# A two-block transformer on one core: own-group compressed scores, one convolution chunk on VectorE, and unread products on TensorE

**Profile.** How to read it: one execution, slowest core, us unless ns; L and a number is a source line. 1 busy time by engine, 2 the same in 40 slices (tenths; PEclk the granted TensorE clock), 3 DMA queues, 4 the chain that set the end, 5 groups by cost and what they waited for, 6 DMA issues and landing times.

```text
span 1819.1 us, 29989 instructions
## 1 busy us (share of the span) xinstructions
PE 1700.5 (93%) x11719; PEld 1564.4 (86%) x11719; DVE 1135.2 (62%) x1646; ACT 821.7 (45%) x1236; POOL 37.8 (2%) x65
## 2 busy tenths in 40 slices
PE   7969999998999999999988789998999989789998
PEld 7947799997878999999987589997999989689997
DVE  4777566655756666766563366666656655666665
ACT  4466454335645433543352454334434354754333
POOL 0000000000000000000003110000000000000000
PEclk9979999999999999999999989999999999889999
DMA  7610255453425655454536345454445445045454
GB/s 272 207 60 1 70 178 201 175 182 128 141 71 199 227 208 204 154 208 173 187 140 195 106 162 208 173 191 166 174 175 201 177 137 185 3 139 208 173 194 152
DMA packets 56366, 295.88 MB, mean 163 GB/s; under 512 B 6640, under 2 KB 7024, under 8 KB 33776
## 3 DMA queue, kind: packets, MB, share of 16 engines
q1 hardware_dynamic: 52224, 281.33, 43.1%
q0 software_dynamic: 4080, 13.70, 2.5%
HBM read 292.77 MB, written 2.23 MB: 162 GB/s over the span
## 4 chain that ended last, share of the span: by engine, by line
PE 87%; DVE 6%; ACT 5%; issue 1%; DMA 1%; POOL 0%; DVEq 0%; SPq 0%; ACTq 0%; POOLq 0%
PE bank L880 18%; PE bank L882 18%; PE bank L881 18%; PE bank L1069 9%; PE bank L1038 3%; PE bank L1040 3%; PE bank L1042 3%; PE bank L899 2%; PE bank L1272 2%; PE bank L1127 1%; PE bank L1085 1%; PE bank L1107 1%; ACT att L597 1%; ACT whi L440 1%; DVE x L1510 1%
## 5 line engine op out<-in xcount | busy, mean ns | idle before, releaser
L880 PE MATMUL bank<-hthi,whi 128*128 128x256 f32 x2144 | 608.2, 284 | 0.0
L882 PE MATMUL bank<-hthi,wlo 128*128 128x256 f32 x2144 | 607.3, 283 | 0.0
L881 PE MATMUL bank<-htlo,whi 128*128 128x256 f32 x2144 | 607.3, 283 | 0.0
L1365 DVE TENSOR_TENSOR wlo<-raw,whi 128x2048 fp32r<-128x2048 f32 x175 | 401.1, 2292 | 103.1 <-ACT whi L440 103.1
L880 PEld LDWEIGHTS bank<-hthi,whi 128*128 128x128 f32 x2144 | 411.8, 192 | 6.7 <-issue 2.1
L881 PEld LDWEIGHTS bank<-htlo,whi 128*128 128x128 f32 x2144 | 411.8, 192 | 4.7
L882 PEld LDWEIGHTS bank<-hthi,wlo 128*128 128x128 f32 x2144 | 411.8, 192 | 0.0
L440 ACT ACTIVATE whi<-raw 128x2048 fp32r<-128x2048 f32 x175 | 334.0, 1908 | 38.7 <-PE bank L882 27.3
L523 ACT ACTIVATE tr<-tr 128x256 f32<-128x256 f32 x132 | 55.2, 418 | 641.8 <-DVE tr L1454 641.8
L1454 DVE TENSOR_TENSOR tr<-bank,rb 128x512 f32<-128x512 f32 x132 | 91.2, 691 | 225.6 <-PE bank L882 225.4
L1371 DVE TENSOR_TENSOR wlo<-raw,whi 128x1024 fp32r<-128x1024 f32 x174 | 212.2, 1219 | 28.4 <-ACT whi L448 28.2
(11 more groups left out here) (250 smaller groups left out, 1999.7 us busy)
## 6 DMA issues: line engine op xcount, KB each, us to landing
raw<-in_stream SPq DMA_DIRECT2D x176, 1024.0 KB, 5.5
raw<-in_stream SPq DMA_DIRECT2D x176, 512.0 KB, 3.6
wide<-in_wide POOLq DMA_DIRECT2D x7, 512.0 KB, 4.3
tr<-in_taps POOLq DMA_DIRECT2D x6, 512.0 KB, 3.6
xn<-gated POOLq DMA_DIRECT2D x12, 142.0 KB, 4.0
proj<-gated POOLq DMA_DIRECT2D x12, 142.0 KB, 3.1
gated<-proj POOLq DMA_DIRECT2D x8, 144.0 KB, 3.1
extra<-gated POOLq DMA_DIRECT2D x8, 142.0 KB, 3.4
```

The source lines that it names most:

```text
L880: nc.tensor.matmul(out, whi_, mhi, start=start, stop=False)
L881: nc.tensor.matmul(out, whi_, mlo, start=False, stop=False)
L882: return nc.tensor.matmul(out, wlo_, mhi, start=False, stop=stop)
L1365: V.tensor_tensor(wlo[:, s, 0:UA], raw[:, s, 0:UA], whi[:, s, 0:UA].bitcast(F32), ALU.subtract)\
```

**Starting point.**

| what | before |
|---|---|
| median of three runs | 1826.09 us (1823.67 to 1826.11) |
| profiled execution, its own time | 1820.93 us |
| span of the profile, mean granted clock | 1819.1 us, 0.97 |
| busy: PE / PEld / DVE / ACT | 93% / 86% / 62% / 45% |
| chain that ended last, by engine | PE 87%, DVE 6%, ACT 5% |
| TensorE's waits for `x` (L1510), total, times, longest | 28.7 us, 10, 4.5 us |
| for `htlo` in front of the products of a stage (L1436) | 16.5 us, 7, 5.6 us |
| for `htlo` of the convolution's LayerNorm (L1897) | 6.9 us, once |
| for the first stacked chunk of the convolution (`gated`) | 5.3 us, once |
| for a later one ("issue", at L1272) | 1.8 us, once |
| for the differential attention's end (L1935) | 4.2 us, once |
| for its probabilities (L1610) | 3.4 us, 6, 1.0 us |

**Reference program.**

```python
def compress(a, pe, w1, b1, w2):                 # 15 blocks of 32 tokens, for each of 4 groups
    blk = a[:, cmp_idx] + pe[:, None, :]
    blk = jnp.swapaxes(blk, 2, 3).reshape(B, n_cmp, G, CMP_BLOCK * DH)
    return jax.nn.gelu(blk @ w1 + b1) @ w2
...
s_c = einsum('bqghd,bjgd->bghqj', qb, k_cmp) * scale - slopes * (tf[:, None] - cmp_mid)
p_c = masked_softmax(s_c, cmp_end <= t[:, None])           # 16 heads, 4 heads to a group
o_c = einsum('bghqj,bjgd->bqghd', p_c, v_cmp)
o = gb[..., 0:1] * o_c + gb[..., 1:2] * o_s + gb[..., 2:3] * o_w
...
# convolution module: pointwise + GLU, 31 taps for each of 1024 channels, LayerNorm, SiLU, pointwise
u = h @ w_pw1 + b_pw1
u = u[..., :D_MODEL] * jax.nn.sigmoid(u[..., D_MODEL:])
c = conv_general_dilated(u, w_dw[:, None, :], padding=[(15, 15)], feature_group_count=D_MODEL) + b_dw
c = jax.nn.silu(_layernorm(c, ln_g, ln_b))
return c @ w_pw2 + b_pw2
```

**Change tried.** Compressed scores hold 15 keys to a head, those of its own group. The four heads of a group lie side by side, so that one transpose takes a group; the values come as `vz`, four copies for each group in which only the rows of one head aren't zero. Half of the transposes of the selected and windowed keys move into the item loop (behind item 4), and the transposes of the compressed probabilities move behind the first two items' scores. The conversion of one weight unit moves into the loop too. The first chunk of the convolution goes to VectorE (31 multiply-adds of 128 x 256, five after each of six later chunks); TensorE convolves seven chunks, three behind. Unread products are added: 18 and 10 around the first transposes of the five stages that follow a half-FFN's or a mixer's norm, 40 after the sums of the LayerNorm, 24 at the head and 24 at the end of the differential attention.

```diff
-BEHIND = 2
+BY_DVE = 1
+AHEAD = 5
+BEHIND = 3
...
+        vz = xn[0:GJ, 1, :].rearrange("p (g h n) -> p g h n", g=G1, h=HPG)
-        sc_cmp = [att[:, 0:H1 * GJ], proj[:, NT * IN_W:NT * IN_W + H1 * GJ]]
+        sc_cmp = [att[:, 0:H1 * NCMP], proj[:, NT * IN_W:NT * IN_W + H1 * NCMP]]
...  TensorE
-            def busy(cnt):
+            def busy(cnt, of=hthi, out=gub[1]):
                 for _ in range(cnt):
-                    nc.tensor.matmul(gub[1][:, 0:T], hthi[:, 0, 0:P], hthi[:, 1, :], start=True, stop=True)
+                    nc.tensor.matmul(out[:, 0:T], of[:, 0, 0:P], of[:, 1, :], start=True, stop=True)
...  operand_ahead; x_operand passes spare=(18, 10) if m in AFTER_POST
+                busy(spare[0], hidhi)
                 one(0)
                 one(1)
+                busy(spare[1], hidhi)
...  attention
                 scores(0)
                 scores(1)
+                busy(spare, hidhi)
+                if entry is not None:
+                    entry()
                 for i in range(cnt + 2):
...
-                        nc.tensor.matmul(out, vcmp[:, :], pct[t][:, h, :], start=True, stop=False)
+                        nc.tensor.matmul(out, vz[:, h // HPG, h % HPG, :], pct[t][:, h // HPG, :], start=True, stop=False)
...  the first attention's entry
             for t in range(NT):
                 for c in range(H1 // 2):
-                    at = (c % 4) * 2 * GJ
-                    ins = nc.tensor.matmul(acc[2 - 2 * t + c // 4][:, at:at + 2 * GJ], qT[:, c, t * P:(t + 1) * P],
-                                           kcz[:, :, :].rearrange("p m n -> p (m n)"), start=True, stop=True)
+                    own_group = slice(c // 2 * NCMP, (c // 2 + 1) * NCMP)
+                    ins = nc.tensor.matmul(acc[2 + t][:, 2 * c * NCMP:2 * (c + 1) * NCMP], qT[:, c, t * P:(t + 1) * P],
+                                           kcz[:, :, own_group], start=True, stop=True)
...
-            rounds("k1", 4, P, lambda q: [(P, P, kd[:, t, g, :, :].rearrange("p d n -> p (d n)"))
-                                          for g in (2 * q, 2 * q + 1) for t in range(NT)])
-            for t in range(NT):
-                pe.wait_ge(ev[f"cp{t}"], 1)
-                rounds(f"pc{t}", 4, P, lambda q: [(GJ, P, pr_cmp[t][:, (4 * q + j) * GJ:(4 * q + j + 1) * GJ])
-                                                  for j in range(4)])
-            taken("pc1", 4)
-            attention("nsa")
+            keys(k1_round(0))
+            keys(k1_round(1))
+            taken("k1", 2)
+            attention("nsa", entry=compressed, besides={K1_ITEM: more_keys})
...  the convolution
-                    if q % 2 and q // 2 >= BEHIND:
+                    if q % 2 and q // 2 - BEHIND >= BY_DVE:
                         convolve(q // 2 - BEHIND)
...
+            busy(40, hidhi)
             step(U_PW2, ready=lambda k: pe.wait_ge(ev["conv_lo"], k // 2 + 1) if k % 2 == 0 else None)
...  the differential attention
-            attention("diff")
+            attention("diff", 24)
+            busy(24, hidhi, acc[3])
...  VectorE, after each gated chunk
+                        if BY_DVE <= c < 7:
+                            conv_taps((c - BY_DVE) * AHEAD, (c - BY_DVE + 1) * AHEAD)
+            conv_taps((7 - BY_DVE) * AHEAD, TAPS, ready=ev["conv_early"])
```

More of the change, by code:

```diff
@@ L50 @@
 FC = FF // P
+HPG = H1 // G1
 TAPS = 31
@@ L178, with k1_round, item_round @@
 AFTER_POST = (5, 6, 7, 8, 9)
+K1_GROUPS = [(0, 1), (4, 5), (2, 3), (6, 7)]
+K1_ITEM = 4
+def k1_round(r):
+    return RD["k1"] + r if r < 2 else RD["nsa"] + K1_ITEM + r - 2
+def item_round(kind, i):
+    return RD[kind] + i + (2 if kind == "nsa" and i >= K1_ITEM else 0)
 def item_blocks(kind, i):
@@ L400, in _ @@
                         pool.wait_ge(s_useb, U_F2 + 2 + 2 * c)
[L401 removed]
+                        if c >= BY_DVE:
+                            pool.dma_start(tap_w[c].rearrange("p g q n -> p (g q n)"), taps_d[c]).then_inc(s_tap, 16)
                 if n == 3:
[L403 removed]
+                    for c in range(BY_DVE, 8):
+                        n_ = c - BY_DVE
                         pool.wait_ge(s_glu, c + 1)
                         pool.dma_start(gated[c], conv_u[:, c, :]).then_inc(s_gtd, 16)
[L406 removed]
+                        if n_ == 0:
                             pool.wait_ge(s_std, RSTD["n5"] + 1)
[L408 to L410 removed]
+                        if n_ >= SLOTS:
+                            pool.wait_ge(s_dw, n_ - SLOTS + 1)
+                        pool.wait_ge(s_gtd, 16 * (n_ + 1))
                         for j in range(STACK):
[L412 removed]
+                            pool.dma_start(stacked[n_ % SLOTS][j * GROUP:(j + 1) * GROUP, :, 0:UPITCH - STACK],
                                            gated[c].rearrange("(g p) n -> p g n", g=STACK)[:, :, j:j + UPITCH - STACK])\
[L414 removed]
+                                .then_inc(s_stk[n_ % SLOTS], 16)
                     pool.wait_ge(s_evd, plan[U_PW2 + 2][3])
@@ L563, in post_mixer, with attention @@
                 sqrt(f"post{k}", 2, D, EPS)
-            def attention(kind):
+            def attention(kind, besides={}):
                 base, cnt = ITEM0[kind], NITEM[kind]
@@ L657, in _ @@
             sqrt_table()
-            hi_a(U_CMP + 3)
             act.wait_ge(ev["w2_done"], 1)
@@ L661, in _ @@
             sqrt("kcmp", 1, DH, EPS)
+            for h in range(HPG):
+                ins = nc.scalar.activation(vz[:, :, h, :], gub[1][0:GJ, 0:G1 * DH].rearrange("p (g n) -> p g n", g=G1),
+                                           ACT.Copy, scale=cols[0:GJ, CO["pick"] + h:CO["pick"] + h + 1])
+            ins.then_inc(ev["vz_ready"], 1)
             r = RD["kcmp"]
@@ L681, in k1_copy, with more_keys @@
                 ins.then_inc(s_tf[rr % 2], 1)
-            k1_copy(0)
             for t in range(NT):
+                k1_copy(t)
                 act.wait_ge(ev[f"cm{t}"], 1)
                 nc.scalar.activation(pr_cmp[t], sc_cmp[t], ACT.Exp).then_inc(ev[f"ce{t}"], 1)
-                k1_copy(t + 1)
-            k1_copy(3)
             for t in range(NT):
[L691 to L696, removed]
-            attention("nsa")
+                r = RD[f"pc{t}"]
+                act.wait_ge(s_tr, r + 1)
+                nc.scalar.activation(pct[t], tp[r % 2][0:GJ, :].rearrange("p (g n) -> p g n", g=G1), ACT.Copy)\
+                    .then_inc(s_tf[r % 2], 1)
+            def more_keys():
+                k1_copy(2)
+                k1_copy(3)
+            attention("nsa", {K1_ITEM: more_keys, 8: lambda: hi_a(U_OUT)})
             for u in range(U_OUT, U_OUT + 3):
@@ L907, in operand, with operand_ahead @@
                        lambda q: [(P, P, src(t, 2 * q + j)) for j in range(min(2, nchunks - 2 * q)) for t in range(NT)])
-            def operand_ahead(name, src, there):
+            def operand_ahead(name, src, there, spare=(0, 0)):
                 def one(q):
@@ L933, in there @@
                         pe.wait_ge(s_x, 4 * m - 2 + q) if m else pe.wait_ge(s_ldx, 16)
-                return operand_ahead(name, lambda t, c: x[:, t, c * P:(c + 1) * P], there)
+                return operand_ahead(name, lambda t, c: x[:, t, c * P:(c + 1) * P], there,
+                                     (18, 10) if m in AFTER_POST else (0, 0))
             def norm_rows(name, m):
@@ L1071, in down_prev, with attention @@
                 ins.then_inc(s_useb, 1)
-            def attention(kind):
+            def attention(kind, spare=0, entry=None, besides={}):
                 base, cnt = ITEM0[kind], NITEM[kind]
@@ L1149, in attention @@
                         transposes(i - 1)
+                    if i in besides:
+                        besides[i]()
                     if i >= 2:
@@ L1190, in _, with q1_rounds @@
             rounds("hx", 1, GJ, lambda q: [(P, GJ, hx[:, j * P:(j + 1) * P]) for j in range(4)])
+            def q1_rounds(first):
+                rounds("q1", 2, P, lambda q: [(P, P, p1[:, t, c * P:(c + 1) * P])
+                                              for c in (2 * (first + q), 2 * (first + q) + 1) for t in range(NT)], first)
             pe.wait_ge(ev["qn_ready"], 1)
-            rounds("q1", 4, P, lambda q: [(P, P, p1[:, t, c * P:(c + 1) * P]) for c in (2 * q, 2 * q + 1) for t in range(NT)])
+            q1_rounds(0)
             pe.wait_ge(ev["gelu_ready"], 1)
-            for v in range(2):
+            w2 = cols[:, CO["w2"]:CO["w2"] + 4 * DH].rearrange("p (a n) -> p a n", a=4)
+            for half in range(2):
+                nc.tensor.matmul(gub[0][0:GJ, 0:DH], hid_k[:, half, :], w2[:, half, :], start=half == 0, stop=half == 1)
+            for g in range(G1):
                 for half in range(2):
-                    ins = nc.tensor.matmul(gub[0][0:GJ, v * DH:(v + 1) * DH], att[:, 720 + (2 * v + half) * GJ:720 + (2 * v + half + 1) * GJ],
-                                           cols[:, CO["w2"] + (2 * v + half) * DH:CO["w2"] + (2 * v + half + 1) * DH],
```

(104 more changed lines are left out.)

65 lines of the change are left out of this document (36 added, 29 removed).

**Estimate beforehand.** TensorE was taken to set the end almost everywhere, by waiting or by a lower clock after waits. First attention 10, convolution 10, products behind norms 6 and the rest 1 sum to 27 us, hence 1800 us, between 1789 and 1812.

**Effect.** Run time went down by 1.5%.

The changed kernel takes 1798.17 us (median of four runs, 1791.44 to 1804.19); the kernel before took 1824.88 us (median of four, 1820.52 to 1826.11). The ratio is 0.9845 with a 95% interval of 0.9824 to 0.9866, a gain of 26.7 us by the medians. The profiled execution of after took 1791.44 us, its span is 1789.6 us and its mean granted clock 0.987 (before 1819.1 us and 0.970), so the two profiles are 29.5 us apart. A profile is one execution: that of after is the fastest of its four, and that of before (1820.93 us) lies 4.2 us under the median of fifteen executions of the same kernel, 1825.12 us. So what two traces show and what the medians show can differ by several microseconds, without the traces saying where.

The account below looks back on a forecast made before the run.

Parts of the forecast that it names:

- the slow stretches of five stages: Stages behind a norm: 6 us at a clock of 0.62 lose some 2.3 us each, about 12, counted half.
- the second wait of such a stage: Stages behind a norm: a second wait behind the first transposes, where no product stands, so half the saving was counted.
- The convolution: Convolution stage: about 10 us saved, by one chunk less on TensorE and waits of 5.3 and 1.8 us removed.
- the lost term: Convolution: VectorE's 31 taps fit only tightly beside the weight stream's remainders, so about 1 us was subtracted.
- The first attention: First attention, where the compressed branch runs alone before the item loop: about 10 us saved.
- fewer columns: First attention's compressed scores: 120 columns become 30 but 32 instructions remain, so 2 of 6.33 us are saved.
- The passes of VectorE and ScalarE: First attention's compressed branch: passes over 960 elements become 240, saving 4 to 5 us on the path.
- The quarter of the transposes: First attention: transposes of the compressed probabilities, 5.41 us for 28, fall to a quarter, saving 4 to 5 us.
- The loop with what was moved into it: First attention's item loop: the key transposes moved into it come back there, costing about 2 us.
- The LayerNorm's 40 products: LayerNorm: the 40 unread products fit into its 6.9 us wait and may give 1 to 2 us.
- The 24 products at the end of the differential attention: End of the differential attention: 24 unread products fit into a 4.2 us wait and give 1 us.
- The 24 at its head: Head of the differential attention: 2.9 us of products before a wait of at most 1.0; 1 lost, since ScalarE paces.

**Why the prediction came out close, and which steps missed.**

The sum, 27 us, met the measured 26.7 because errors of both signs cancel.

The main cause of the gain is TensorE's clock behind the waits for a norm. With the 18 and 10 unread products alone, in five stages, the kernel took 1812.4 us instead of 1825.1; without the ten, the otherwise complete change took 1808.2 instead of 1798.2. In the kernel before, the granted clock was 0.50 up to 1277 us behind such a wait, and the work from the third round of transposes to the fourth took 3.45 us; with the products alone the clock was 1.00 and it took 1.90. The prediction reckoned about 12 us for the slow stretches of five stages, and halved them to 6, on the ground that no product stands in the second wait of such a stage. That step was wrong. The two transpose rounds of the code run together as soon as the first wait ends, the ten follow them, and the second wait belongs to the third round: the ten stand in it. The five stages gained 10.2 us in the trace, and 9.8 with the products alone. The ten are needed for it: with the 18 alone the second wait was 2.48 us of idleness, the clock fell as before, and the five stages were 0.5 us slower than before. Whether the ten would do without the 18 wasn't run.

The Trainium skill, TensorE: Matmul & The Clock Gate, section "What's actually happening", gives the gate two settings, 1.2 and 2.4 GHz. The traces agree: the granted clock is 0.50 or 1.00 where it doesn't change within a stretch, as on either side of 1277 us in the kernel before.

The convolution was put at 10 us: a chunk of 3.6 us less on TensorE, a wait of 5.3 us for a transfer and a later one of 1.8 us gone, 1 us lost to VectorE. Its mechanism held; by the traces the lost term was too small, 2.7 us instead of 1. The stage went from 81.5 to 73.5 us, 8.0. Five taps take VectorE 2.56 us right ahead of a weight remainder, TensorE waited 2.5 us for it, and the clock fell to 0.50 behind that wait. Starting one chunk later, alone, brought the stage to 77.0 us; the chunk on VectorE brought the rest. The time of the whole kernel doesn't decide it: with both steps together and nothing else of the change it fell by 10.0 us (6.9 to 13.0), with the later start alone by 9.7 (6.8 to 13.3).

The first attention was put at 10 us, the upper end of its terms, which add up to 8 to 10. Alone it measured 6.3 us (ratio 0.9966, 0.9950 to 0.9981); in the profile of the whole change 7.1. The mis-sized terms: fewer columns were to save 2 us of the scores and saved none. At a clock of 0.50, eleven of their matmuls ran in two microseconds with 120 columns and with 30; that the scores took 7.0 us in one profile and 4.8 in another, against 6.3 before, is the clock. The passes of VectorE and ScalarE were to give 4 to 5 us. What the branch gained from the first score to the loop, beyond the scores and the transposes of the probabilities, is 2.4 us in the trace, and that holds the key transposes moved out of it too; TensorE waits 3.8 us there for copies of the keys by ScalarE. The quarter of the transposes came as forecast: 6.4 us (1.03 and 5.41) became 1.9. The loop with what was moved into it gave back 2.3 us in this profile, about 2 forecast, but 3.9 in the profiles of three other kernels with this part, where the clock was 0.72 on average over six microseconds early in the loop.

The LayerNorm's 40 products were to give 1 to 2 us, and their stretch gained 0.03 in the trace. In one block they end 2.1 us ahead of the next matmul, and the clock falls behind that gap. Spread in two blocks they hold the clock at 1.00, but only 0.35 us comes of it, because TensorE then waits 0.95 us for a weight remainder, a wait that the kernel before and the whole change don't have: by the trace the conversion of weights paces this stretch then, not TensorE. That the lower clock there costs what it stretches was the wrong assumption.

The 24 products at the end of the differential attention were put at 1 us, and that stretch gained 3.6 in the trace: they filled the wait for the norm, and the clock, 0.57 on average from 1580 to 1592 us in the kernel before, was back at 1.00 when the transposes came. No run had these 24 alone; but two other kernels with them gained 3.2 and 3.7 us in this stretch, and four without them 0.7 us at most. The 24 at its head were to lose 1 us and lost 1.6; leaving them out gave 1.8 back, so ScalarE doesn't absorb the delay of the first item.

2.2 us of the profile's gain lie in the latent attention, which wasn't edited. Over a stretch where the profile of before has a fall of the clock (0.89 on average over 16 us) and that of after has none (1.00), after gained 1.4 of them. That fall stands in five of the eight profiles, with the first attention's change and without it. Such falls may also be why single runs of one kernel lie up to 13 us apart: of the first attention's part alone, the two fastest of ten have a mean granted clock of 0.972 and the two slowest 0.967. That wasn't tried by itself.

**What to carry to other kernels.**

Unread products pay where TensorE's clock would otherwise be low in a stretch that TensorE itself paces, and every wait of a chain has to be looked at by itself: filling the first of two gave nothing, filling both gave 2 us a stage, and filling the second alone wasn't tried. Ahead of a stage that waits for something else, or of a loop that another engine paces, they gave nothing (0.03 us) or cost time (1.6 us) here. Work handed to an engine with idle time goes behind what TensorE needs from that engine next, and narrower matmuls need not gain: here 120 columns and 30, each with a weight load of its own, ran at the same pace.

**What the runs showed that was not expected.**

- Behind the 40 products in one block came an idle stretch of 2.1 us, and the clock fell (0.50 from 1024 us on) although the wait had been filled up to there; with the same 40 in two blocks, and gaps of 1.3 and 0.6 us, it stayed at 1.00.
- 32 score instructions of 30 columns took 7.01 us at a clock of 0.50, and 32 of 120 columns 6.33 us, at 0.50 up to 109.6 us and at 1.00 for the last microsecond: the time followed the clock, not the columns.
- Ten runs of one kernel, the first attention's part alone, lay between 1813.6 and 1826.4 us; four of the products alone between 1811.1 and 1813.8. The cause of the wider spread stays open; the slower of the ten have the lower mean clock.
